# Query products from the unscaled residual, with the norm's scale applied to the scores

### Which function is being tuned?

```python
def rms_norm(x, g):
    y = x * lax.rsqrt(jnp.mean(x * x, axis=-1, keepdims=True) + RMS_EPS)
    return y * g

def peer(h, w_q, sub_keys, w_down, w_up):          # h: (1, 256, 1024)
    q = (ht @ w_q).reshape(T, 8, 2, 128)
    scores = jnp.einsum('thic,hikc->thik', q, sub_keys)
    sv, si = lax.top_k(scores, 16)
    ...                                            # 16 best experts of each head, softmax gate
    hid = gelu(einsum('cd,ckd->ck', xb, w_down[eb]))
    return einsum('ck,ckd->cd', gb * hid, w_up[eb])

for layer in range(2):
    x = x + mixer(rms_norm(x, norm_mix[layer]))    # attention and pooling, then a gated MLP
    x = x + peer(rms_norm(x, norm_ffn[layer]), ...)
return rms_norm(x, norm_final)
```

### Which lines change?

The first transposes now read the residual `xs` and wait for it alone, and the split into `hh` and `hl` runs ahead of the norm on ScalarE and VectorE. The norm's scale of a row, which is common to all its scores, is applied as ScalarE copies the scores out of PSUM. The normed rows are still written; TensorE transposes them into the same banks ahead of query block 4, once the split has been read from there, and ScalarE takes `hT` from this second set. GpSimd's program is as it was.

```diff
@@ ScalarE
                 prime(ACT.Sqrt)
                 for b in range(Q_FROM, Q_FROM + 3):
                     high(b)
+                split_chunks(hT_psum, 8 * l + 4, 4, lambda c: gam[:, 2 * l + 1, c:c + 1])
                 norm_stats(xs, hn, x_ready, 8 * l)
+                query_norm = norms[0]
                 high(Q_FROM + 3)
-                split_chunks(hT_psum, 8 * l + 4, 4, lambda c: gam[:, 2 * l + 1, c:c + 1])
...
                 act.wait_ge(hng_done, l + 1)
-                act.wait_ge(hl_done, 3 * DC * (l + 1))
                 for b in range(Q_FROM + 4, Q_FROM + 12):
                     high(b)
                     if b < Q_FROM + 8:
+                        act.wait_ge(normed_psum, (DC // 2) * (l + 1))
                         for c in (2 * (b - Q_FROM - 4), 2 * (b - Q_FROM - 4) + 1):
...
                 take_queries(1)
+                act.wait_ge(rinv_done, query_norm)
                 for i in range(8):
                     act.wait_ge(sc_psum, 8 * l + i + 1)
-                    nc.scalar.activation(scores[i // 4][:, i % 4 * 512:(i % 4 + 1) * 512],
-                                         ps[:, i, :], ACT.Copy).then_inc(sc_sb, 1)
+                    nc.scalar.activation(scores[i // 4][:, i % 4 * 512:(i % 4 + 1) * 512], ps[:, i, :], ACT.Copy,
+                                         scale=rinv[:, 2, i // 4:i // 4 + 1]).then_inc(sc_sb, 1)
@@ TensorE
-                transpose_halves(hn, 4, hT_psum, hn_done, QUARTERS * l)
+                for k in range(2):
+                    pe.wait_ge(x_ready, 8 * l + 3 + k)
+                    transpose_half(xs, 4, hT_psum, k)
                 for b in range(Q_BLOCKS):
...
                     high_ready(Q_FROM + b, l)
+                    if b == DC // 2:
+                        pe.wait_ge(hn_done, QUARTERS * (l + 1))
+                        pe.wait_ge(hl_done, 3 * DC * (l + 1))
+                        transpose_tokens(hn, 4, normed_psum)
                     if b == DC:
                         pe.wait_ge(hT_done, DC * (l + 1))
@@ VectorE
                 dve.wait_ge(x_ready, 8 * l + 4)
+                split_chunks(range(DC), paired(4), lambda c: gam[:, 2 * l + 1, c:c + 1])
                 norm_tokens()
-                split_chunks(range(DC), paired(4), lambda c: gam[:, 2 * l + 1, c:c + 1])
```

More of the change, by code:

```diff
@@ L255, in build_trunk @@
             sem("sumsq_done"), sem("total_done"), sem("std_done"), sem("rinv_done"))
-        hn_done, hT_psum = sem("hn_done"), sem("hT_psum")
+        hn_done, hT_psum, normed_psum = sem("hn_done"), sem("hT_psum"), sem("normed_psum")
         hh_done, hl_done = sem("hh_done"), sem("hl_done")
@@ L751, in transpose_half @@
                     transpose_tokens(src, bank, done, range(k * DC // 4, (k + 1) * DC // 4))
[L753 to L757, removed]
                 def multiply(b, i, c, operand, banks):
```

### What did one profiled run look like?

One profiled execution on the slowest core, in us unless ns is written; L12 is line 12 of the kernel. 1 busy time (PEld: TensorE's weight loads), 2 busy tenths in 40 slices (PEclk: granted clock), 3 DMA queues, 4 the chain that ended last, 5 costly groups with the idle time before them and its releaser, 6 DMA issues.

```text
span 1694.9 us, 28724 instructions
## 1 busy us (share of the span) xinstructions
PE 1651.6 (97%) x9176; PEld 1491.7 (88%) x9176; DVE 1197.5 (71%) x3368; ACT 754.8 (45%) x1535; POOL 515.9 (30%) x344
## 2 busy tenths in 40 slices
PE   7989999999999999999999899999999999999997
PEld 6789999999999877778877899999999988887775
DVE  0721949688884788889823258695888658998886
ACT  5654221244432555555555533213444235555554
POOL 5565022111121233433067720220211203434320
PEclk9999999999999999999999999999999999999999
DMA  7444689878889899999865446997887889999994
GB/s 269 119 133 138 196 273 361 287 224 262 267 266 337 275 337 338 339 338 358 269 225 156 148 146 195 342 337 222 267 265 255 307 293 335 346 346 341 346 327 145
DMA packets 125779, 454.67 MB, mean 268 GB/s; under 512 B 14448, under 2 KB 14832, under 8 KB 125296
## 3 DMA queue, kind: packets, MB, share of 16 engines
q1 hardware_dynamic: 88816, 319.17, 55.7%
q0 software_dynamic: 36864, 134.23, 22.7%
HBM read 452.30 MB, written 1.05 MB: 267 GB/s over the span
## 4 chain that ended last, share of the span: by engine, by line
PE 84%; DMA 8%; ACT 3%; DVE 3%; issue 1%; POOL 1%; SPq 0%; DVEq 0%; ACTq 0%; POOLq 0%
PE ps L694 83%; DMA raw<-in_wu 5%; DMA raw<-in_wm 2%; DMA raw<-in_wd 1%; ACT w_hi L439 1%; POOL w_lo L379 1%; DVE w_lo L1303 1%; PE ps L702 1%; ACT arena L429 1%; DVE ps L1342 0%; DVE hT_lo L1372 0%; ACT L418 0%; ACT arena L488 0%; DVE total L1041 0%; PE ps L825 0%
## 5 line engine op out<-in xcount | busy, mean ns | idle before, releaser
L694 PE MATMUL ps<-arena,raw 128*128 128x192 f32 x4096 | 684.7, 327 | 1.8 <-DMA raw<-in_wd 1.7
L694 PEld LDWEIGHTS ps<-arena,raw 128*128 128x128 f32 x4096 | 663.3, 191 | 5.2 <-DMA raw<-in_wd 3.8
L439 ACT ACTIVATE w_hi<-raw 128x1024 fp32r<-128x1024 f32 x336 | 355.0, 1060 | 353.0 <-DMA raw<-in_wu 261.9
L694 PE MATMUL ps<-w_hi,hT_lo 128*128 128x512 f32 x1728 | 463.5, 398 | 6.9 <-DVE hT_lo L1372 4.2
L694 PEld LDWEIGHTS ps<-w_hi,hT_lo 128*128 128x128 f32 x1728 | 328.4, 192 | 91.8 <-DVE hT_lo L1372 22.1
L1303 DVE TENSOR_TENSOR w_lo<-raw,w_hi 128x1024 fp32r<-128x1024 f32 x256 | 312.9, 1222 | 91.2 <-ACT w_hi L439 51.0
L388 POOL DMA_INDIRECT arena<-in_wu,ret x128 | 195.3, 1525 | 389.8 <-DVE ps L1342 289.1
L388 POOL DMA_INDIRECT arena<-in_rows,ret x128 | 120.1, 938 | 603.6 <-DVE arena L1223 437.5
L694 PE MATMUL ps<-w_lo,hT_lo 128*128 128x512 f32 x1024 | 279.9, 395 | 0.0
L694 PEld LDWEIGHTS ps<-w_lo,hT_lo 128*128 128x128 f32 x1024 | 196.1, 192 | 41.6
L379 POOL TENSOR_TENSOR w_lo<-raw,w_hi 128x1024 fp32r<-128x1024 f32 x80 | 193.2, 2422 | 125.5 <-ACT w_hi L439 75.5
(11 more groups left out here) (121 smaller groups left out, 1235.7 us busy)
## 6 DMA issues: line engine op xcount, KB each, us to landing
raw<-in_wd SPq DMA_DIRECT2D x256, 512.0 KB, 5.2
raw<-in_wu SPq DMA_DIRECT2D x256, 512.0 KB, 6.2
raw<-in_wm SPq DMA_DIRECT2D x80, 512.0 KB, 3.7
arena<-in_subk SPq DMA_DIRECT2D x2, 1024.0 KB, 10.0
arena<-in_rows,ret POOLq DMA_INDIRECT x128, 6.0
arena<-in_wu,ret POOLq DMA_INDIRECT x128, 8.0
xs<-in_x SPq DMA_DIRECT2D x2, 512.0 KB, 5.9
arena<-in_poolm SPq DMA_DIRECT2D x1, 1024.0 KB, 7.6
```

The lines of the kernel that those rows point to most:

```text
L439: nc.scalar.activation(whs[:, s], raw[:, s, :], ACT.Copy).then_inc(whi_done, 1)
L694: return nc.tensor.matmul(out, lhsT, rhs, start=start, stop=stop, skip_group_check=shared)
```

### How long did it take before?

| what | value |
|---|---|
| time, median of 3 runs | 1698.25 us (1694.74 to 1701.96) |
| profiled execution, its own time | 1696.73 us |
| its span in the trace | 1694.9 us |
| TensorE busy | 1651.6 us, 97% of the span |
| VectorE, ScalarE, GpSimd busy | 71%, 45%, 30% |
| granted TensorE clock, mean | 0.994 |
| chain that ended last | TensorE 84%, DMA 8%, ScalarE 3%, VectorE 3% |
| TensorE idle ahead of the transposes of `hn`, until L1060 | 4.5 us in layer 0, 4.8 us in layer 1 |

### What did the forecast say?

The prediction took TensorE to bound this stretch. Per layer it summed -3.7 (earlier start) + 4.3 (stall) + 3.1 (second transposition) = +3.7 us, somewhat less in layer 1; about +7 us in all, 1705 us, range 1699 to 1710.

### Did it help?

The edit hardly moved the run time (+0.28%).

| what | before | after |
|---|---|---|
| time, median of 20 runs | 1696.82 us (1692.97 to 1701.96) | 1701.49 us (1696.95 to 1709.92) |
| ratio after to before | | 1.0028, 95% interval 1.0017 to 1.0038 |
| span of the profiled execution | 1694.9 us | 1701.5 us |
| TensorE's last mixer product to first query product, layer 0 / 1 | 7.5 / 8.1 us | 2.5 / 2.5 us |
| TensorE's last mixer product to query block 4, layer 0 / 1 | 19.1 / 20.5 us | 21.8 / 21.6 us |

The change costs 4.7 us, 0.28%, within the forecast range but less than the 7 us forecast. The queries do start 5 us sooner; by block 4 the lead is gone. The last two rows add up to 5.3 us over both layers. The profiled spans differ by 6.6 us, which is one execution of each; the stages behind the scores differ by a few us from one execution to the next.

What follows compares the result with a forecast made beforehand.

Steps and rivals of the forecast that it cites:

- queries that start sooner: At the handover from mixer to query products, transposes and the queries behind them start some 3.7 us earlier per layer.
- second transposition: Ahead of query block 4, 16 more transposes in TensorE's own order cost about 3.1 us per layer, hidden behind nothing.
- new stall: At query block 2, TensorE waits about 4.3 us per layer for GpSimd's low part, wanted at 115.4, ready at 119.7.
- The forecast's other case: At query block 2, GpSimd's part comes in time after all: 0.6 us a layer won, 1697 us.
- the slower outcome: After the new stall TensorE also runs slower and later weight loads slip behind GpSimd: 2 us more a layer, 1709 us.
- nothing later gives slack: Behind the query blocks no later slack was seen, as queries, scores and down products follow in TensorE's order; no size given.

### Why was the prediction mostly right, and which terms were off?

The forecast was 1705 us, 7 us above the time before; the change measured 1701.49 against 1696.82 us. The steps of the forecast are the right ones: queries that start sooner, a second transposition, a new stall. Three of their sizes were off, and the sum came near partly by luck, as the errors have different signs.

**The main cause of the loss is a stall that the change makes itself.** It puts the norm behind the split, so the normed rows come late; GpSimd, in program order, multiplies them by gamma before it makes the low part of query block 2; TensorE waits for that part, 4.31 us in layer 0 and 4.29 us in layer 1. With that product, and ScalarE's wait for it, moved three blocks back and everything else of the change kept, the kernel took 0.9964 of the time before instead of 1.0028: the stall, with what hangs on it, is worth 0.64%, about 11 us, more than twice the loss. Moved back one block, the wait was 2.52 us and the ratio 1.0001. The second transposition is the second cost, 4.9 us when it was added alone. Against both stand 10.6 us by which the queries start sooner in the two layers together. As an estimate, -10.6 + 11 + 4.9 = +5.3 us, where 4.7 were measured: with one of the two costs gone, the change would about break even or win.

**The new stall was forecast at 4.3 us and measured 4.3 us, but both its ends were 1.2 us off, so the agreement is partly luck.** From the last mixer product, the low part was expected after 15.9 us and came after 14.7; TensorE was expected to want it after 11.6 us and did after 10.4. TensorE's end hung on the first transposes, which were taken at their old 3 us and took 1.7. GpSimd's end hung on them for the larger part: ScalarE's split behind them ended 0.7 us sooner than expected; the rest came from the norm's steps behind it. The forecast's other case, in which the low part comes in time, was priced at 0.6 us a layer won; with the stall taken out as above, about 6 us were won over both layers, as the queries gained more and the second transposition cost less than it assumed.

**The start of the queries was undersized.** The step was that transposes and queries start 3.7 us earlier. The transposes did (a wait of 4.51 us became 0.78), but the queries started 5.0 us sooner in layer 0 and 5.6 us in layer 1. The old transposes stood behind a wait, ran at a granted clock of 0.55 in layer 0 and 0.50 in layer 1, and took 3.0 and 3.3 us; the new ones ran at 1.00 and took 1.7.

**The second transposition was oversized on TensorE.** It was priced at 3.1 us per layer from that same first set at the low clock, and took 1.7 us (124.61 to 126.28 in layer 0). Left out was a smaller price behind block 4: 0.7 us per layer up to the score copies. ScalarE waits for the second set and rounds the later weights later, so GpSimd's low parts come later too; 0.4 us of it is TensorE's wait for the low part of block 7, the rest isn't located. The second transposition added alone to the kernel before cost 0.29% (0.13 to 0.44), 4.9 us, where these two parts give 2 x (1.7 + 0.7) = 4.8.

**The clock behind the stall stood only in the sentence on the slower outcome, and belonged in the sum.** After the 4.3 us wait the clock is 0.51, and block 2's low products and block 3 take 1.6 us more in layer 0 (1.13 + 4.29 us instead of 0.96 + 2.88) and 1.4 us more in layer 1. That outcome, a lower clock and later weights, was priced at 2 us more a layer, and both came: 1.6 and 1.4 us of clock, and the 0.7 us behind block 4. The time still stayed below the 1709 us given for it, because the two terms above were off to the other side.

With measured terms, layer 0 reads: -5.0 (queries sooner) + 4.3 (stall) + 1.6 (clock) + 1.7 (second set) = +2.6 us from the last mixer product to block 4, where the two traces show 21.8 - 19.1 = 2.7, and 0.7 us more by the score copies. Layer 1 reads -5.6 + 4.3 + 1.4 + 1.7 = +1.8, where the traces show 1.1, and 0.7 more: in the kernel before, the low clock behind the old wait reached into the first queries there (0.74 in the 3.6 us behind the transposes), which made them 0.8 us slower. Both layers together come to 5.3 us by the traces, against 4.7 measured.

The claim that nothing later gives slack held as far as the score copies: no stretch up to there wins the loss back. Behind them the two profiled executions differ both ways: from layer 0's first score copy to layer 1's last mixer product the change takes 772.6 us instead of 775.3, and from layer 1's first score copy to the end 708.1 instead of 704.7. A small part of the outcome could hide there.

### What carries over to other kernels?

When a result is moved later to free one engine, list every reader of it, also the ones that the change doesn't touch: a reader on an in-order engine holds up all that stands behind it, here the weights of the engine that was to gain. Where nothing needs its result soon, move such a reader back together with its source: here three blocks turned the loss into a gain of 6 us, and one block only made up for the loss. And take the price of an operation from rows at the clock at which it will run: the same 16 transposes took 3.0 us behind a wait and 1.7 us within a busy stretch.

### What did the runs show of the hardware?

Behind a long wait TensorE's granted clock fell to half, 1.2 GHz. In the five traces this happened after each of the eight waits of 2.52 to 4.77 us at this handover: it was granted 0.50 to 0.55 for 3 us and more of the work behind them, and it stayed at 1.00 (2.4 GHz) after the waits of 0.78 and 1.21 us. A stall so costs more than its length: with GpSimd's product of rows and gamma one block later, the transposes behind the 2.52 us wait took 3.3 us in layer 0 instead of 1.7. Short waits did not always leave it up: in the kernel before it also fell at the step from the down to the up products of layer 0, behind waits of 1.38 and 0.48 us, though it stayed up behind one of 1.50 us ahead of other transposes at 910 us. The stretches there (interval in us, its length, busy us and count of PE, PEld, DVE, ACT, POOL, granted TensorE clock, DMA share, GB/s):

```profile
546.00:548.00 2.00, 1.52 (x6) 0.93 (x6) 2.00 (x5) 2.00 (x5) 0.00 (x0) 0.98 0.74 229
548.00:550.00 2.00, 2.00 (x6) 1.56 (x5) 0.57 (x3) 1.42 (x4) 0.00 (x0) 0.50 0.88 248
550.00:552.00 2.00, 2.00 (x7) 1.59 (x7) 1.50 (x2) 1.03 (x2) 0.00 (x0) 0.67 0.77 264
```

VectorE's steps on SBUF waited for GpSimd's. The norm's first small step, on two numbers per partition (L1043), took 0.16 us with GpSimd idle. With GpSimd's product moved back it ran beside a low part that GpSimd was making and took 1.22 us, and it ended as that ended (110.01 + 1.22 = 111.23 and 108.80 + 2.41 = 111.21). The norm's four scalings took 1.68 us alone and 5.96 us beside two low parts. The Trainium skill, SBUF — State Buffer, section "Who interferes with whom", says that the two engines share a pair of ports that one of them holds for a whole instruction, and that a VectorE instruction with two SBUF inputs, or `tensor_scalar` in a 2-port mode, contends for it with a GpSimd instruction that reads SBUF. By that rule the small step had to wait for the end of GpSimd's instruction; the trace agrees, with 1.22 us instead of 0.16. So moving GpSimd's work is not free for VectorE: with the product three blocks back, the second transposes waited 1.2 us per layer for rows that VectorE wrote late.
